# Where a tuned encoder-layer kernel puts its splits, additions and final multiplies: a reorder in chunk 2, in the last chunk and in the closing RMSNorm

**Profile.** How to read it: one execution, slowest core, us unless ns; L and a number is a source line. 1 busy time by engine, 2 the same in 40 slices (tenths; PEclk the granted TensorE clock), 3 DMA queues, 4 the chain that set the end, 5 groups by cost and what they waited for, 6 DMA issues and landing times.

```text
span 1147.4 us, 15385 instructions
## 1 busy us (share of the span) xinstructions
PE 1117.8 (97%) x5528; PEld 928.9 (81%) x5528; DVE 769.8 (67%) x1353; ACT 535.6 (47%) x1018; POOL 197.5 (17%) x202
## 2 busy tenths in 40 slices
PE   6999999999999999999999999999999999999995
PEld 5898888789999988888788778888888888888874
DVE  4625314477666556464977997949859769589497
ACT  5521213366576545264334345255264353452555
POOL 2430496121214000200100100001001001010025
PEclk9999999999999999999999999999999999999998
DMA  9522112575445442521210210221112112201204
GB/s 236 141 74 56 47 46 83 114 165 114 86 86 129 115 134 83 165 83 46 74 37 1 74 47 27 74 74 37 55 56 74 37 37 74 70 18 60 74 19 147
DMA packets 54235, 90.97 MB, mean 79 GB/s; under 512 B 5904, under 2 KB 23312, under 8 KB 54160
## 3 DMA queue, kind: packets, MB, share of 16 engines
q1 hardware_dynamic: 54160, 89.99, 28.5%
HBM read 68.97 MB, written 4.19 MB: 64 GB/s over the span
## 4 chain that ended last, share of the span: by engine, by line
PE 87%; DVE 7%; ACT 2%; issue 1%; DMA 1%; POOL 0%; POOLq 0%; SPq 0%; ACTq 0%; DVEq 0%
PE ps L1051 24%; PE ps L1053 24%; PE ps L1052 24%; PE ps L1259 5%; DVE xr L2017 2%; PE ps L1281 2%; PE ps L951 2%; PE ps L1217 1%; DVE w_lo L1862 1%; DVE uv_lo L1883 1%; PE ps L1232 1%; PE ps L1218 1%; PE ps L1201 1%; PE ps L1244 1%; DMA pj<-x_prompt 1%
## 5 line engine op out<-in xcount | busy, mean ns | idle before, releaser
L1051 PE MATMUL ps<-w_hi,uv_hi 128*128 128x512 f32 x448 | 177.1, 395 | 2.7 <-DVE w_lo L1862 1.4
L1051 PE MATMUL ps<-hT,w_hi 128*128 128x512 f32 x448 | 177.1, 395 | 0.0
L1053 PE MATMUL ps<-w_hi,uv_lo 128*128 128x512 f32 x448 | 176.8, 395 | 0.0
L1053 PE MATMUL ps<-hT,w_lo 128*128 128x512 f32 x448 | 176.8, 395 | 0.0
L1052 PE MATMUL ps<-hT,w_hi 128*128 128x512 f32 x448 | 176.7, 395 | 0.0
L1052 PE MATMUL ps<-w_lo,uv_hi 128*128 128x512 f32 x448 | 176.7, 394 | 0.0
L1001 DVE SCALAR_TENSOR_TENSOR w_lo<-w_raw,w_gain,w_hi 128x512 fp32r<-128x512 f32 (+1 forms) x88 | 70.6, 807 | 141.1 <-ACT w_hi L992 140.3
L2017 DVE TENSOR_TENSOR xr<-ps,xr 128x512 f32<-128x512 f32 x224 | 140.3, 677 | 6.6 <-PE ps L1053 6.2
L992 ACT ACTIVATE w_hi<-w_raw,w_gain 128x512 fp32r<-128x512 f32 (+1 forms) x88 | 61.4, 703 | 172.1 <-PE ps L1053 167.5
L1051 PE MATMUL ps<-w_hi,hT 128*128 128x512 f32 (+1 forms) x320 | 120.7, 377 | 0.0
L1053 PE MATMUL ps<-w_hi,hT 128*128 128x512 f32 (+1 forms) x320 | 119.3, 373 | 0.0
(11 more groups left out here) (159 smaller groups left out, 2012.0 us busy)
## 6 DMA issues: line engine op xcount, KB each, us to landing
w_raw<-w_in SPq DMA_DIRECT2D x48, 256.0 KB, 2.6
stk<-stg SPq DMA_DIRECT2D x32, 256.0 KB, 3.6
w_raw<-w_out SPq DMA_DIRECT2D x32, 256.0 KB, 2.6
raw<-w_down SPq DMA_DIRECT2D x32, 256.0 KB, 2.9
turn<-w_down SPq DMA_DIRECT2D x32, 256.0 KB, 2.9
w_raw<-w_up SPq DMA_DIRECT2D x24, 256.0 KB, 2.8
turn<-w_up SPq DMA_DIRECT2D x24, 256.0 KB, 2.9
raw<-w_up SPq DMA_DIRECT2D x24, 256.0 KB, 2.9
```

Source lines behind the costliest of these rows:

```text
L1051: nc.tensor.matmul(out, a_hi, b_hi, start=first, stop=False, skip_group_check=onto)
L1053: return nc.tensor.matmul(out, a_lo, b_hi, start=False, stop=last, skip_group_check=onto)
```

**Starting point.**

- time, 3 runs: 1147.22, 1149.58, 1151.62 us; median 1149.58 us
- the profiled execution: 1149.14 us, of which the span from first to last instruction is 1147.4 us
- busy in the span: PE 97%, PE weight load 81%, DVE 67%, ACT 47%, POOL 17%
- granted TensorE clock, mean: 0.996 of full speed
- chain that ended last: 87% PE, 7% DVE, 2% ACT

**Reference program.**

```
h = rms_norm(x, norm_attn_g);  proj = h @ w_in            # 1024 -> 2304
ya = global attention (8 heads, 2 kv heads, rotary);  yb = neighbourhood attention (8 heads)
x = x + concat(rms_norm(ya), rms_norm(yb)) @ w_out
u = rms_norm(x, norm_mlp_g) @ w_up                        # 1024 -> 4096
x = x + square(relu(u)) @ w_down                          # 4096 -> 1024
y = x * rsqrt(mean(x * x) + 1e-6) * final_norm_g          # the closing RMSNorm, over 1024 columns
```

**Change tried.** Six things are different. In chunk 2, VectorE makes the four low parts of S1 ahead of the low parts of weight block 3 and not behind them; the low parts of weight block 4 come ahead of the first two low parts of S4, and ScalarE's high parts of weight block 4 ahead of its first two high parts of S4. In the last chunk, `add_x(c, 3)` stands ahead of the low parts of S3. In the closing norm GpSimd makes only the four gain products of sequence 0; ScalarE multiplies in the token factors of sequence 0 between its squares; VectorE makes the early halves of sequence 1 in one instruction each (`finish_early`), and some of its additions and means change places. The stores go out in the written order `STORE_ORDER`, with a semaphore of early halves for each sequence.

```diff
--- before.py
+++ after.py
@@ -536,7 +536,7 @@
         c_added = sem("c_added")
         u_hi_ready = sem("u_hi_ready")
         u_lo_ready = sem("u_lo_ready")
-        early_out = sem("early_out")
+        early_out = [sem(f"early_out{b}") for b in range(NB)]
         late_out = sem("late_out")
 
         block = ctx.enter_context(nc.Block())
@@ -642,7 +642,10 @@
             return slice(PC, D) if late == (t < TPB) else slice(0, PC)
 
         LAST_SQUARES = [(t, late) for late in (False, True) for t in range(TPB)] + [
-            (4, False), (5, False), (4, True), (6, False), (5, True), (7, False), (6, True), (7, True)]
+            (4, False), (5, False), (4, True), (6, False), (7, False), (5, True), (6, True), (7, True)]
+
+        STORE_ORDER = [(0, True), (1, True), (0, False), (1, False), (2, True), (3, True), (2, False), (4, True),
+                       (4, False), (3, False), (5, True), (5, False), (6, True), (6, False), (7, True), (7, False)]
 
         def late_square_no(t):
 
@@ -836,11 +839,13 @@
 
             sp.wait_ge(seven_full, 2 * VERS * (S_CH - SEVEN))
             sp.dma_start(out_gain[:, :], final_gain.to_broadcast([P, D])).then_inc(gain_landed, 16)
-            for t in range(NT):
-                for late, ready in ((True, late_out), (False, early_out)):
-                    sp.wait_ge(ready, t + 1)
-                    cols = half_of(t, late)
-                    sp.dma_start(tok_rows(ys_out[t // TPB], t)[:, :, cols], yo[:, t, cols]).then_inc(y_stored, 16)
+            for t, late in STORE_ORDER:
+                if late:
+                    sp.wait_ge(late_out, t + 1)
+                else:
+                    sp.wait_ge(early_out[t // TPB], t % TPB + 1)
+                cols = half_of(t, late)
+                sp.dma_start(tok_rows(ys_out[t // TPB], t)[:, :, cols], yo[:, t, cols]).then_inc(y_stored, 16)
             sp.wait_ge(y_stored, 16 * 2 * NT)
 
 
@@ -1624,10 +1629,10 @@
                 seven_high(c, 2)
                 block_squares(c, 0)
                 u_high(c, "A11")
+                seven_high(c, 4)
                 if c == SEVEN:
                     for kt in range(2):
                         h_high_s4(kt)
-                seven_high(c, 4)
                 copy_banks(c, 3)
                 copy_banks(c, 2)
                 seven_high(c, 5)
@@ -1814,15 +1819,24 @@
                 act.wait_ge(rstd_ready, norm_no(3, t) + 1)
                 act.wait_ge(xg_ready, t + 1)
                 cols = half_of(t, False)
-                nc.scalar.mul(yo[:, t, cols], yo[:, t, cols], rstd[:, 3, t, 0:1]).then_inc(early_out, 1)
-
-            for t, late in LAST_SQUARES[2 * TPB:]:
-                final_square(t, late)
-                if late:
-                    final_root(t)
-                    if t > TPB:
-                        early_scale(t - 1)
-            early_scale(NT - 1)
+                nc.scalar.mul(yo[:, t, cols], yo[:, t, cols], rstd[:, 3, t, 0:1]).then_inc(early_out[0], 1)
+
+            final_square(4, False)
+            early_scale(0)
+            final_square(5, False)
+            early_scale(1)
+            final_square(4, True)
+            final_root(4)
+            final_square(6, False)
+            early_scale(2)
+            final_square(7, False)
+            final_square(5, True)
+            final_root(5)
+            early_scale(3)
+            final_square(6, True)
+            final_root(6)
+            final_square(7, True)
+            final_root(7)
 
 
         @block.vector
@@ -2032,13 +2046,19 @@
                 nc.vector.scalar_tensor_tensor(yo[:, t, cols], xr[:, t, cols], rstd[:, 3, t, 0:1], out_gain[:, cols],
                                                ALU.mult, ALU.mult).then_inc(late_out, 1)
 
+            def finish_early(t):
+
+                cols = half_of(t, False)
+                nc.vector.scalar_tensor_tensor(yo[:, t, cols], xr[:, t, cols], rstd[:, 3, t, 0:1], out_gain[:, cols],
+                                               ALU.mult, ALU.mult).then_inc(early_out[1], 1)
+
             def last_down_low():
                 c = NCHUNK - 1
                 u_low(c, "S4")
                 down_low(c, 5, 0)
                 down_low(c, 5, 1)
+                add_x(c, 3)
                 u_low(c, "S3")
-                add_x(c, 3)
                 down_low(c, 4, 0)
                 down_low(c, 4, 1)
                 u_low(c, "A22")
@@ -2055,18 +2075,22 @@
                 half_mean(4, 5)
                 add_x(c, 6, (0,))
                 finish(2)
+                add_x(c, 4, (3,))
                 half_mean(5, 6)
-                add_x(c, 4, (3,))
                 finish(3)
-                half_mean(6, 7)
                 add_x(c, 6, (1,))
                 finish(4)
+                half_mean(6, 7)
+                add_x(c, 6, (2,))
+                finish_early(4)
                 half_mean(7, 8)
-                add_x(c, 6, (2,))
                 finish(5)
                 add_x(c, 6, (3,))
+                finish_early(5)
                 finish(6)
+                finish_early(6)
                 finish(7)
+                finish_early(7)
 
             def chunk_up():
                 c = 1
@@ -2096,10 +2120,11 @@
                 seven_low(c, 1)
                 sum_t3(c, True)
                 sum_t2(c, True)
-                seven_low(c, 3)
                 if c == SEVEN:
                     for kt in range(4):
                         h_low_s1(kt)
+                seven_low(c, 3)
+                if c == SEVEN:
                     h_sums_s4(0)
                     h_sums_s4(1)
                 made_11(c, 0)
@@ -2110,9 +2135,10 @@
                 if c == SEVEN:
                     h_sums_s4(2)
                     h_sums_s4(3)
+                seven_low(c, 4)
+                if c == SEVEN:
                     h_low_s4(0)
                     h_low_s4(1)
-                seven_low(c, 4)
                 seven_low(c, 5)
                 if c == SEVEN:
                     h_low_s4(2)
@@ -2516,14 +2542,6 @@
             pool.wait_ge(lo_split, down_piece(NCHUNK - 1, 4, 1) + 1)
             gain_early(2)
             gain_early(3)
-            for t in range(TPB):
-                pool.wait_ge(xg_ready, t + 1)
-                pool.wait_ge(rstd_ready, norm_no(3, t) + 1)
-                cols = half_of(t, False)
-                nc.gpsimd.tensor_scalar(yo[:, t, cols], yo[:, t, cols], rstd[:, 3, t, 0:1], None,
-                                        ALU.mult).then_inc(early_out, 1)
-            for t in range(TPB, NT):
-                gain_early(t)
 
 
 def kernel(**inputs):
```

**Outcome.** The edit hardly moved the run time (-0.47%).

The changed kernel takes 1144.14 us, median of six runs (1143.70 to 1145.23), beside 1149.31 us for the kernel before in six runs on the same chip (1147.22 to 1151.62). The ratio is 0.9953, with a 95% interval of 0.9939 to 0.9967: 5.2 us less, where 5.3 were forecast. The profiled execution of the changed kernel took 1145.23 us, the longest of its six, with a span of 1143.4 us; against the profile before that is only 4.0 us less.

The account below looks back on a forecast made before the run. TensorE, busy 1117.8 of 1147.4 us, was taken to bound nearly all of the program. Chunk 2's 2.95 plus the end's 2.3 us, say 5.3, took the median from 1149.58 to 1144.3 us; 8-in-10 range 1142.5 to 1147.0.

Parts of the forecast that it names:

- The stall of chunk 2, 2.95 us: Chunk 2, product 4: filling VectorE's pause (1.90 us) and moving the weight ahead (1.21 us) removes TensorE's whole 2.95 us stall.
- The swap, priced at 0.2 us: Last chunk, addition ahead of S3's low parts: these meet GpSimd's second product and lose 0.2 us, bounds 0 and 1.2.
- stay beside: Last chunk: the 1.27 us half mean of four tiles stays as it is, with GpSimd's third and fourth product beside it.
- the signs that the prediction named: Profile after: among others, last store issued 5.3 us earlier, and VectorE without a wait from the last weight split on.
- the smaller meeting: Last chunk: S3's low parts meet the end of GpSimd's second product, 0.2 us lost.
- The rival "a whole product": Last chunk: GpSimd holds up S3's low parts for a whole product, tail gains 1.2 us, not 2.3: 1145.4 us; chance 0.12.
- TensorE's gain, counted at nothing: Last chunk: TensorE starts product 5 some 1.2 us earlier, worth nothing because VectorE is the engine without a pause.
- about 0.9 us: Last chunk: TensorE, now early, waits this long at product 6 for the addition of product 4's tile 0.
- The closing norm, 2.3 us with the swap's 0.2 in it: Closing norm: with GpSimd done early, VectorE's chain runs without waits; end 2.3 us earlier, bounds 1.2 and 2.6.
- The slower rival: Closing norm: VectorE's twelve multiplies take 1.83 us by starts instead of 0.66, 14.0 us more: 1158.3 us; chance 0.03.
- the one in which the stores bound the end: End of kernel: the last six stores, close together, land 0.7 us later than before: 1145.0 us; chance 0.07.

Follow-up runs that it names:

- The two halves: Kernel before with only S1's low parts moved into VectorE's pause, or only block 4's weight ahead of S4's low parts: 1147.82 and 1148.68 us, one execution each.
- the longer stall: Kernel before with two unused 128x512 reductions on VectorE ahead of weight block 4 of chunk 2: 1152.47 us, ratio 1.0018.
- first products later: Changed kernel with GpSimd's first two gain products released later, by the additions of product 3: 1146.19 us, one execution.
- the two kernels with late products: Changed kernel with GpSimd's gain products of tiles 2 and 3 behind the first half mean, with the swap 1142.60 us, without it 1143.66 us.

**Why the prediction was right, and where it was not.**

The two large terms, chunk 2 and the closing norm, came out by the mechanism that the prediction gave. The price of the swap did not, and that the median still came out within 0.2 us of the forecast is luck.

**The stall of chunk 2, 2.95 us.** Shown as reckoned. The pause is filled, block 4's weight is ready ahead of need, TensorE doesn't wait, and the section is 3.00 us shorter in the changed kernel and in the kernel with these edits alone. The two halves by themselves gave 1.87 and 1.12 us. What the reckoning left out is TensorE's clock. It took the stall's price to be its length, and the profile of before does show 1.00 behind it. The execution with the swap alone had 0.50 behind the same stall, 2.8 us more, and the longer stall cost 1.5 us more behind it. The Trainium skill (TensorE: Matmul & The Clock Gate, Part 1: The HAM clock gate) says that the gate passes either all pulses or half of them, for 2.4 or 1.2 GHz; the 0.50 of these windows is the lower of the two. The medians would fit a stall that cost more than its length in part of the executions: the kernel before ranges over 5.0 us in eleven runs, with mean clocks from 0.992 to 0.997, the one with only the chunk-2 edits over 0.8 us in five, and its gain by medians is 4.5 us. But they don't prove how much is due to it: the kernel with only the closing norm keeps the stall, has mean clocks of 0.996 to 0.998 in its six runs, and still gained 4.2 us by medians where its last part gained 2.3. How often the clock falls behind this stall stays open: of the three profiles that show it unchanged (before, closing norm only, swap alone) one has the fall.

**The swap, priced at 0.2 us.** This step failed. The part that I priced, the end of GpSimd's second product in the low parts of S3, measured 0.24 us. The step said that products three and four "stay beside" the half means, and so it gave them no price. But with the additions moved ahead GpSimd's first two products no longer end just before the third (2.44 us of idle time stands there now, 1.28 without the swap), and the third, released when the weight split of block 4 ends, holds up the second of A22's low parts by 1.10 us. With the 0.24 and the 0.33 wait of VectorE for TensorE that is 1.67 us, and the last parts with and without the swap differ by 1.5 to 1.7, outside the bounds of 0 and 1.2. Moving GpSimd's products behind the half means takes away the 1.10 and the 0.33 us and leaves the 0.24, so the contention is shown to be the cause. Two of the signs that the prediction named failed with this step: the last store is 3.86 us earlier and not 5.3, and VectorE has a wait of 0.33 us. The Trainium skill (GPSIMD Engine Reference, section 1, Specifications), which was named for the smaller meeting, tells of GpSimd's interfaces to SBUF being shared with VectorE, and the trace agrees: 2.38 us for the pair where the product takes the turn, 1.28 where it stands elsewhere. The rival "a whole product" thus came true in its size, 1.1 us, but at another instruction than the one it named.

Why GpSimd wins that turn with the swap (2.38 or 2.39 us in the changed kernel's two profiles and those of three kernels built on the swap: swap alone, first products later, old store order) and loses it without (1.28 or 1.29 in every profile without the swap) stays open. The third product waits for the same split in both, and in both it starts 0.15 or 0.16 us behind the start of A22's low parts. GpSimd's idle time ahead of it is the difference that I could name; the kernel meant to test it gave 1.83 us of idle time and the long pair, and in the kernel before GpSimd's first product had to wait although GpSimd had been idle for 4.68 us. So idle time alone doesn't decide.

**TensorE's gain, counted at nothing.** It brought nothing in this kernel, as forecast: the wait at product 5 went and came back at product 6. The size, "about 0.9 us", was wrong: 2.3 us, or 2.11 in the row. It follows from the same miss: VectorE came to product 4's additions 1.34 us later (1.10 and 0.24), and 0.9 and 1.34 are 2.2. That TensorE then ran at the lower clock was not foreseen. With GpSimd's products out of the way the gain may be worth about 0.3 us, as the two kernels with late products suggest.

**The closing norm, 2.3 us with the swap's 0.2 in it, so 2.5 alone.** The last part gained 2.3 us with the norm alone and 2.6 with the norm and chunk 2 (34.36 to 32.07 and to 31.79). The steps hold: multiplies at 0.75, no wait of ScalarE for GpSimd, no root late for VectorE, the queue of stores no limit. The slower rival, multiplies at 1.83 us, did not occur, nor did the one in which the stores bound the end: landings are 2.9 to 3.7 us, beside 2.8 to 3.6 before, and their order made no difference.

**The sum.** In one profile against the other: 0.4 us from the start-up, 3.0 from chunk 2, 0.3 given back between chunk 2 and the last one, and 0.9 from the last part (34.36 to 33.47), together the 4.0 of the two spans. The median gained 5.2, for the profiled execution of the changed kernel was 1.1 us slower than its median (1145.23 and 1144.14) and that of before 0.2 us faster (1149.14 and 1149.31). So the swap's 1.3 to 1.5 us that were not foreseen were covered by about as much that the terms didn't hold either, and for which no run shows a cause. A forecast of the total can be met with two wrong terms in it.

**What to carry to other kernels.**

When an edit moves work of one engine, follow the second engine through the whole stretch, not to the first place where the two meet: the product that cost most here was two further on, and was set free by something that the edit didn't touch. Where GpSimd makes elementwise products of SBUF tiles beside a VectorE that has no pause, release them so that they run beside VectorE's instructions that read PSUM; here that one line was worth 1.4 us by medians in the kernel with the swap, and nothing that the medians show in the one without it, where TensorE and ScalarE were next in line. And price a stall of a busy TensorE at its length at least: what the clock does behind it can come close to doubling the bill (2.8 us behind a stall of 3), in some executions and not in others.

**What the runs showed of the hardware.**

- A turn that VectorE loses to GpSimd costs a 128x512 subtraction of two SBUF tiles 1.1 us (2.38 instead of 1.28 for the pair), and a tiny instruction as much: the half means of 128x4 took 1.26 us beside a product and 0.16 us away from it. GpSimd's product loses 0.8 to 1.0 us when it is the one that waits (3.38 or 3.55 us for two instead of 2.56).
- Beside additions that read PSUM neither is held up: GpSimd's two products took 2.55 us at 1112.54, and the additions 2.47 for four.
- Behind a stall of 3 us in a program that is otherwise dense, TensorE's granted clock stayed at 1.00 in one execution and was 0.50 for some 6 us in another, of the same instructions up to there. Behind the shorter stall of 2.3 us in the last chunk it fell in all four profiles that have it (0.68 and 0.58 in the changed kernel's windows).
